# Another order of the loads and splits in the head of a hybrid attention layer, with the pool input one tile later

**Profiler page.** One profiled execution on the slowest core, in us unless ns is written; L12 is line 12 of the kernel. 1 busy time (PEld: TensorE's weight loads), 2 busy tenths in 40 slices (PEclk: granted clock), 3 DMA queues, 4 the chain that ended last, 5 costly groups with the idle time before them and its releaser, 6 DMA issues.

```text
span 606.8 us, 8690 instructions; the slowest of 8 cores (597.2 to 606.8 us)
## 1 busy us (share of the span) xinstructions
PE 589.3 (97%) x3496; PEld 523.5 (86%) x3496; DVE 370.0 (61%) x539; ACT 309.4 (51%) x507; POOL 36.4 (6%) x83
## 2 busy tenths in 40 slices
PE   6999889999999999999999999999999999999996
PEld 5888688888888888898998999988998998998994
DVE  3577645755666648857946876656664644645624
ACT  4676531433455454676764663645644535435322
POOL 0004010100000010000000110000000100000001
PEclk8999889999999999999999999999999999999999
DMA  7997415232233230134557374351475365465301
GB/s 186 321 275 231 126 42 161 77 140 77 72 109 113 75 122 26 65 104 176 154 212 261 139 263 155 104 208 55 170 269 201 140 214 201 149 222 185 139 0 70
DMA packets 26456, 91.16 MB, mean 150 GB/s; under 512 B 7952, under 2 KB 8976, under 8 KB 19632
## 3 DMA queue, kind: packets, MB, share of 16 engines
q1 hardware_dynamic: 26416, 90.60, 44.1%
HBM read 89.54 MB, written 1.05 MB: 149 GB/s over the span
## 4 chain that ended last, share of the span: by engine, by line
PE 86%; SPq 6%; DMA 3%; DVE 2%; ACT 1%; issue 1%; DVEq 0%; POOLq 0%; POOL 0%; ACTq 0%
PE banks L151 25%; PE banks L153 25%; PE banks L152 25%; PE banks L1495 4%; DMA x_raw<-in_xT 3%; PE banks L1485 2%; PE banks L1475 2%; PE banks L1476 2%; SPq L446 1%; SPq L482 1%; SPq L472 1%; PE banks L1452 1%; DVE w_lo L975 1%; ACT q L657 1%; PE banks L1632 0%
## 5 line engine op out<-in xcount | busy, mean ns | idle before, releaser
L1243 DVE TENSOR_TENSOR ring_lo<-raws,ring_hi 128x2048 fp32r<-128x2048 f32 x52 | 117.6, 2288 | 33.0 <-ACT ring_hi L743 33.0
L151 PE MATMUL banks<-w_lo,x_hi 128*128 128x512 f32 x256 | 103.4, 404 | 4.6 <-DVE w_lo L975 4.5
L152 PE MATMUL banks<-w_hi,x_hi 128*128 128x512 f32 x256 | 101.1, 395 | 0.0
L153 PE MATMUL banks<-w_hi,x_lo 128*128 128x512 f32 x256 | 101.1, 395 | 0.0
L743 ACT ACTIVATE ring_hi<-raws 128x2048 fp32r<-128x2048 f32 x52 | 97.8, 1914 | 4.7 <-DMA raws<-in_stream 2.6
L151 PE MATMUL banks<-hT_lo,ring_hi 128*128 128x256 f32 x304 | 86.0, 283 | 0.0
L153 PE MATMUL banks<-hT_hi,ring_lo 128*128 128x256 f32 x304 | 86.0, 283 | 0.0
L152 PE MATMUL banks<-hT_hi,ring_hi 128*128 128x256 f32 x304 | 86.0, 283 | 0.0
L151 PEld LDWEIGHTS banks<-w_lo,x_hi 128*128 128x128 f32 x256 | 49.1, 192 | 14.6 <-issue 5.0
L152 PEld LDWEIGHTS banks<-hT_hi,ring_hi 128*128 128x128 f32 x304 | 58.3, 192 | 0.6
L151 PEld LDWEIGHTS banks<-hT_lo,ring_hi 128*128 128x128 f32 x304 | 58.3, 192 | 0.5
(11 more groups left out here) (219 smaller groups left out, 1155.4 us busy)
## 6 DMA issues: line engine op xcount, KB each, us to landing
raws<-in_stream SPq DMA_DIRECT2D x52, 1024.0 KB, 6.0
x_raw<-in_xT SPq DMA_DIRECT2D x16, 512.0 KB, 4.9
x_row<-in_x SPq DMA_DIRECT2D x16, 512.0 KB, 4.9
keys_raw<-in_w_in SPq DMA_DIRECT2D x12, 512.0 KB, 11.1
keys_raw<-in_w_in SPq DMA_DIRECT2D x8, 256.0 KB, 9.4
own_raw<-in_own_xT SPq DMA_DIRECT2D x4, 288.0 KB, 12.7
own_rows<-in_own_x SPq DMA_DIRECT2D x1, 1024.0 KB, 11.6
x_row<-in_mem SPq DMA_DIRECT2D x2, 512.0 KB, 3.2
```

The lines of the kernel that those rows point to most:

```text
L151: pe.matmul(out, w_hi, x_lo, start=start, stop=False)
L152: pe.matmul(out, w_hi, x_hi, start=False, stop=False)
L153: return pe.matmul(out, w_lo, x_hi, start=False, stop=stop)
L1243: dve.tensor_tensor(ring_lo[ring_slot(j)], raws[raw_slot(j)], f32(ring_hi[ring_slot(j)]), ALU.subtract).then_inc(ring_lo_done, 1)
```

**Starting point.**

| | us |
|---|---|
| median of 3 runs | 608.79 (605.39 to 609.53) |
| the profiled execution, its own time | 608.56 |
| its span on the slowest core, and on all cores | 606.8; 597.2 to 606.8 |
| TensorE busy | 589.3 (97%) |
| VectorE / ScalarE busy | 370.0 (61%) / 309.4 (51%) |
| tenths of TensorE busy, first 8 of 40 slices | 6 9 9 9 8 8 9 9 |
| mean busy share of the DMA engines, tenths, first 8 slices | 7 9 9 7 4 1 5 2 |
| GB/s, first 8 slices | 186 321 275 231 126 42 161 77 |

**Reference program.**

```python
h = _rmsnorm(x, norm_mix_pre)                      # x: 1 x 2048 x 1024, f32
proj = h @ w_in                                    # w_in: 1024 x 2048: q, k, v, u of 512 columns each
q, k = _rope(q, cos, sin), _rope(k, cos, sin)      # 4 heads x 2 components x 64
a = softmax(q1 k1) - lam * softmax(q2 k2)          # causal, per block of 128 queries
o_attn = _rmsnorm(a @ v, subln_gain) * (1 - lam_init)
o_pool = _multiscale_pool(u, pool_w, pool_scale)   # causal window means of 2, 4, 8, 16 tokens, minus u, times pool_w
x = x + _rmsnorm(concat([o_attn, o_pool]) @ w_out, norm_mix_post)
m = _rmsnorm(mem, norm_mem)                        # 256 memory rows, cross attention, 4 heads x 256
x = x + _rmsnorm(cross_attention(_rmsnorm(x, norm_cross_pre) @ w_cq, m @ w_ckv) @ w_co, norm_cross_post)
z = square(relu(_rmsnorm(x, norm_mlp_pre) @ w_up)) @ w_down
return x + _rmsnorm(z, norm_mlp_post)
```

**Modification.** The head now loads block 0 of the key weights first, then half a tile of `x` for token tile 0, the gain and half a tile for token tile 1, and goes on in halves; the key projections of tiles 0 and 1 alternate block by block. The value weights are loaded ahead of the first row tile, tile 2 ahead of the core's own tokens, and tile 4 ahead of the weights of the pool input. ScalarE splits tile 2 while token tile 0 is worked on; in tile 3 VectorE rotates the queries with no split of the pool input's weights ahead of them. `pool_input` comes after tile 4 instead of tile 3, and what follows from it (window sums, means, pool product and its split) moves a tile with it. The query weights are loaded once the key weights are split, where they waited for the split of the value weights. There are 20 warm-up matmuls instead of 14. In HBM, `w_in` is laid out so that each block of 128 features x 512 columns is one piece of 256 KB; before, a partition's 8 blocks lay side by side, and a block was 128 runs of 2 KB, 16 KB apart.

```diff
@@ -50,7 +50,7 @@
 
 
 W_K, W_V, W_Q, W_U = range(4)
-Q_AFTER, U_AFTER = 2, 3
+Q_AFTER, U_AFTER = 2, 4
 ROTATIONS = [("k", t) for t in range(Q_AFTER + 1)] + [("q", 0), ("q", 1)] + [("k", t) for t in range(Q_AFTER + 1, TILES)]
 ROTATION = {what: n for n, what in enumerate(ROTATIONS)}
 
@@ -101,9 +101,14 @@
 VALUE_STEPS = [(h, r, n) for r in range(2) for h in range(HEADS) for n in range(CHUNKS[r])]
 VS = {step: n for n, step in enumerate(VALUE_STEPS)}
 A_STEPS = VS[0, 1, 0]
-WARM_UP = 14
+WARM_UP = 20
 TAIL = TILES - 3
 FIRST_GAP = 8
+
+
+def x_half(t, n):
+
+    return 2 * n + t + 1 if t < 2 else 2 * t + n + 1
 
 
 def first_chunk(i):
@@ -341,6 +346,7 @@
         qT_mm, q_hi_done, q_lo_done = sem("qT_mm"), sem("q_hi_done"), sem("q_lo_done")
         kT_mm, k_hi_done, k_lo_done = sem("kT_mm"), sem("k_hi_done"), sem("k_lo_done")
         x_raw_in, x_raw_1_in, x_row_in = sem("x_raw_in"), sem("x_raw_1_in"), sem("x_row_in")
+        x_half_in = [sem(f"x_half_in{t}") for t in range(2)]
         tables_in = [sem(f"tables_in{b}") for b in range(2)]
         x_hi_done, x_lo_done, v_copied = sem("x_hi_done"), sem("x_lo_done"), sem("v_copied")
         pool_in, u_scaled, window_step = sem("pool_in"), sem("u_scaled"), sem("window_step")
@@ -440,15 +446,22 @@
             def _(sp):
                 def w_load(what):
                     if what > W_V:
-                        sp.wait_ge(w_lo_done, KD * what)
+                        sp.wait_ge(w_lo_done, KD * (W_K + 1 if what == W_Q else W_Q + 1))
                     for n in range(KD // 2):
                         ks = slice(2 * n, 2 * n + 2)
-                        sp.dma_start(w_raw[what][:, ks], a["w_in"][what][:, ks]).then_inc(w_in[n], 16)
+                        sp.dma_start(w_raw[what][:, ks], a["w_in"][what][ks].rearrange("k p n -> p k n")).then_inc(w_in[n], 16)
 
                 def tile_load(t):
-                    if t > 1:
-                        sp.wait_ge(x_lo_done, 2 * t)
-                    sp.dma_start(raw_rows(t), a["xT"][t]).then_inc(x_raw_1_in if t == 1 else x_raw_in, 16)
+                    sp.wait_ge(x_lo_done, 2 * t)
+                    sp.dma_start(raw_rows(t), a["xT"][t]).then_inc(x_raw_in, 16)
+
+                def half_load(t, n):
+                    ks = X_HALVES[n]
+                    landed = (x_raw_1_in if t else x_raw_in) if n else x_half_in[t]
+                    sp.dma_start(raw_rows(t)[:, ks], a["xT"][t][:, ks]).then_inc(landed, 16)
+
+                def first_w_load(k):
+                    sp.dma_start(w_raw[W_K][:, k], a["w_in"][W_K][k]).then_inc(first_w_in[k], 16)
 
                 def table_load(t):
                     if t >= 2:
@@ -464,15 +477,20 @@
                     sp.dma_start(x_row, rows).then_inc(x_row_in, 16)
 
 
+                first_w_load(0)
+                half_load(0, 0)
                 sp.dma_start(gain_mix_pre[:], a["norm_mix_pre"]).then_inc(gain_in, 16)
-                tile_load(0)
-                for k in range(KD):
-                    if k == KD // 2:
-                        tile_load(1)
-                    sp.dma_start(w_raw[W_K][:, k], a["w_in"][W_K][:, k]).then_inc(first_w_in[k], 16)
+                half_load(1, 0)
+                for k in range(1, KD // 2):
+                    first_w_load(k)
+                half_load(0, 1)
+                half_load(1, 1)
+                for k in range(KD // 2, KD):
+                    first_w_load(k)
+                w_load(W_V)
                 row_load(("key", 0))
                 table_load(0)
-                w_load(W_V)
+                tile_load(2)
                 for n in range(4):
                     ks = slice(2 * n, 2 * n + 2)
                     sp.dma_start(own_raw[:, ks], a["own_xT"][:, ks]).then_inc(own_in[n], 16)
@@ -482,21 +500,22 @@
                     sp.dma_start(dst, a[name]).then_inc(small_in, 16)
                 row_load(("key", 1))
                 table_load(1)
-                tile_load(2)
                 w_load(W_Q)
                 row_load(("key", 2))
                 table_load(2)
+                tile_load(3)
                 sp.dma_start(own_rows[:, 0:2], a["own_x"].rearrange("(t p) n -> p t n", p=P)).then_inc(own_rows_in, 16)
                 sp.dma_start(own_rows[:2 * HALO, 2], a["halo_x"]).then_inc(own_rows_in, 16)
-                tile_load(3)
-                w_load(W_U)
                 row_load(("key", 3))
                 table_load(3)
+                tile_load(4)
+                w_load(W_U)
                 for n, name in enumerate(("lambda_q1", "lambda_k1", "lambda_q2", "lambda_k2")):
                     sp.dma_start(lam_in[:, n], a[name].partition_broadcast(P)).then_inc(lam_in_done, 16)
                 sp.dma_start(sub_gain[:], a["subln_gain"].partition_broadcast(P)).then_inc(lam_in_done, 16)
                 for t in range(4, TILES):
-                    tile_load(t)
+                    if t > 4:
+                        tile_load(t)
                     row_load(("key", t))
                     table_load(t)
                     if t == U_AFTER + 2:
@@ -634,17 +653,18 @@
                     act.wait_ge(x_row_in, 16 * (KEY_ROWS.index(what) + 1))
                     square(STAT[what], x_row, x_row)
 
+                def x_split_half(t, n):
+                    ks = X_HALVES[n]
+                    act.activation(x_hi[x_buffer(t)][:, ks], raw_rows(t)[:, ks], ACT.Copy).then_inc(x_hi_done, 1)
+
                 def x_split(t):
-                    if t == 1:
-                        act.wait_ge(x_raw_1_in, 16)
-                    else:
-                        act.wait_ge(x_raw_in, 16 * max(t, 1))
+                    act.wait_ge(x_raw_in, 16 * t)
                     if t == TILES - 1:
                         act.wait_ge(scores_mm, A_CHUNKS)
-                    elif t >= 2:
+                    else:
                         act.wait_ge(v_mm, t - 1)
-                    for ks in X_HALVES:
-                        act.activation(x_hi[x_buffer(t)][:, ks], raw_rows(t)[:, ks], ACT.Copy).then_inc(x_hi_done, 1)
+                    for n in range(2):
+                        x_split_half(t, n)
 
                 def q_high(r):
 
@@ -745,23 +765,38 @@
 
                 act.wait_ge(const_done, 1)
                 act.activation(minus_half[:], ones[:, :HEADS], ACT.Copy, scale=-0.5).then_inc(const_done, 1)
-                x_split(0)
+                act.wait_ge(x_half_in[0], 16)
+                x_split_half(0, 0)
                 act.wait_ge(gain_in, 16)
-                w_split(W_K, range(KD // 2))
-                x_split(1)
+                w_split(W_K, (0,))
+                act.wait_ge(x_half_in[1], 16)
+                x_split_half(1, 0)
+                w_split(W_K, range(1, KD // 2))
+                act.wait_ge(x_raw_in, 16)
+                x_split_half(0, 1)
+                act.wait_ge(x_raw_1_in, 16)
+                x_split_half(1, 1)
                 w_split(W_K, range(KD // 2, KD))
+                w_split(W_V)
                 row_square(("key", 0))
-                w_split(W_V)
                 for t in range(TAIL):
                     if t == Q_AFTER:
                         w_split(W_Q)
                         row_square(("key", t))
+                    if t == Q_AFTER + 1:
+                        row_square(("key", t))
                     if t == U_AFTER:
                         w_split(W_U)
-                        row_square(("key", t))
-                    if 1 <= t:
+                    if t == U_AFTER + 4:
+                        act.wait_ge(y_mm, 1)
+                        for g in range(GROUPS):
+                            done = act.activation(y_hi[:, g], ps[:, 6 + g // 2, g % 2 * TOK:(g % 2 + 1) * TOK],
+                                                  ACT.Copy, scale=pool_scale[:, g:g + 1])
+                        done.then_inc(y_hi_done, 1)
+                    if 2 <= t:
                         x_split(t + 1)
                     if t == Q_AFTER + 1:
+                        k_high(t - 1)
                         for r in range(2):
                             q_high(r)
                     if Q_AFTER < t:
@@ -770,7 +805,7 @@
                         act.wait_ge(spread_mm, 1)
                         act.activation(own_rstd_b, ps[:, SPREAD_BANK, :OWN], ACT.Copy).then_inc(spread_copied, 1)
                         act.wait_ge(small_in, 16 * 7)
-                    if 1 <= t:
+                    if 1 <= t and t != Q_AFTER + 1:
                         k_high(t - 1)
                     if t == 1:
                         for n in range(4):
@@ -784,21 +819,16 @@
                     if t == 6:
                         act.wait_ge(lam_step, 2)
                         act.activation(lam_exp[:], lam_dot[:], ACT.Exp).then_inc(lam_exp_done, 1)
-                    if t == 5:
+                    if t == U_AFTER + 2:
                         act.wait_ge(pool_in, 32)
                         act.activation(pw_hi, pw_raw, ACT.Copy).then_inc(pw_hi_done, 1)
```

(101 more changed lines are left out.)

**Effect.** New time over old: 0.9851, so faster.

| | before | after |
|---|---|---|
| median, us | 608.26 (605.39 to 609.53) | 599.4 (598.6 to 600.13) |
| ratio, after to before | | 0.9851, 95% interval 0.9816 to 0.9886 |
| the profiled execution: fastest to slowest core, us | 597.2 to 606.8 | 593.2 to 596.5 |
| mean of its 8 cores, us | 601.8 | 595.5 |

The change makes the kernel 1.5% faster, 8.9 us by the medians. The slowest core gains 10.3 us and the mean core 6.3 us, because the cores now lie closer together. One of the four runs of the kernel after was disturbed on one die: it counts in the median of 599.4 us but not in the range and the ratio, and the median of the other three, 598.7 us, is the figure to set against the experiments.

What follows compares the result with a forecast made beforehand. TensorE was taken to bound the kernel (97% busy). Head 1.8 + 2, tile 3 4.5 + 2, less 1 for new waits, made 9.3 us: 608.8 to 599.5 us, predicted between 595 and 604 us.

Steps and rivals of the forecast that it cites:

- Tile 3, first step: In tile 3, TensorE's waits for the rotated queries (2.6 us) and their low part (1.9 us) go away: 4.5 us gained.
- Tile 3, second step: In tile 3, the low clock costs 2.4 us (0.08 and 0.16 of 10 us), of which 2 us is counted as gained.
- The start, first step: In the head, 20 warm-up matmuls at 0.445 us end near 9.9 us with the first key block split: 1.8 us gained.
- The start, second step: In the head, no idle stretch after the warm-up brings the clock up early: 2 of 2.7 us counted as gained.
- New waits of 1 us for the value weights: Value weights are wanted 4 us earlier while the DMA engines are full from 15 to 20 us: 1 us lost.
- The way to the other side: Head stays load-bound and gains nothing; pool work ahead of the first scores stalls TensorE: 615 us; slower by over 1%, 0.04.

**Why the prediction was right, and which of its steps missed.**

**Main cause.** The gain comes from the pool input moving one token tile later. Before, it stood in the same tile as the rotation of the queries: VectorE split its weights ahead of that rotation, and it wanted the queries' low part at once. TensorE stopped twice, for 2.6 and 1.9 us on the slowest core, and its granted clock then read 0.92, 0.84 and 0.90 from 60 to 90 us. With the pool input a tile later and the old head kept, the kernel took 601.1 us (ratio 0.9906, interval 0.9877 to 0.9934); with everything of the change but the pool input in its old place it took 606.3 us, against 607.1 us before (0.9992, interval 0.9974 to 1.001). The whole change took 599.4 us against 608.3 us. The run of 601.1 us also kept the earlier load of tile 4, ahead of the pool input's weights, and the rotation with no weight split ahead of it; by themselves, with the pool input in its old place, these two gave nothing (607.4 us against 607.9 us, ratio 0.9994). It kept the new places of the queries' splits as well, which no run tries alone.

**The total** was forecast as 599.5 us and came out at 599.4 us (the median of its three fastest runs is 598.7 us). That is nearer than its parts deserve, and the closeness is luck: the clock term of tile 3 was too small, and the start was built on a matmul time that did not hold. On the traced slowest core the head gave 2.3 us (forecast 2.8) and the stretch around tile 3 gave 8.2 us (forecast 6.5), 10.45 us together; the two traced executions lie 9.9 us apart by their own times (608.56 and 598.68 us) and the medians of all runs 8.9 us.

**Tile 3, first step: both waits go away (4.5 us).** Right. No wait of either kind is in the trace after, on any core. Neither half of the repair is enough: with the rotation alone moved ahead of the weight split the kernel took 608.6 us (ratio 1.0016), since the wait for the low part grew from 1.9 to 5.0 us on the slowest core; with tile 4 loaded ahead of the weights as well it took 607.4 us (0.9994), with 2.1 to 3.4 us of that wait left.

**Tile 3, second step: 2 us for the low clock.** Too small. The forecast read the clock up to 80 us. It was 0.90 from 80 to 90 us too (core 1, kernel before; the clock is the third number from the end):

```profile
80.00:90.00 10.00, 10.00 (x70) 10.00 (x70) 3.14 (x5) 1.91 (x4) 1.31 (x2) 0.90 0.07 20
```

So the loss on the slowest core was about 0.8 + 1.6 + 1.0 = 3.4 us, and 3.4 + 4.5 = 7.9 us is close to the 8.2 us (51.45 to 43.30) by which the stretch from the transpose of tile 2's keys to that of tile 4's got shorter. By the Trainium skill, TensorE: Matmul & The Clock Gate, section "Wait — 56ns, not 53.3ns?", matmuls of 512 columns start 426.7 ns apart at the lower level and 215.7 ns apart at the upper one. The traces here agree at the lower level (0.42 to 0.43 us) and show 0.23 us at the upper one, so a matmul of this kernel costs 0.2 us more in a slow stretch.

**The start, first step: the first real matmul at 9.9 us, for 1.8 us.** Wrong in size and in reason. The forecast gave each of 20 warm-up matmuls the 0.445 us of the 14 before; all 20 took 6.88 us, and real work began at 7.61 us, 4.1 us earlier. Both figures are of the slowest core, and it is not a typical one here: its 14 warm-up matmuls took the longest of the eight cores before (6.23 us, 4.99 to 5.94 us on the others), and in the mean of the cores real work began 2.6 us earlier (at 8.4 instead of 11.0 us). The longer warm-up is not what did it: with 14 warm-up matmuls and all else of the change real work began at 8.0 us in the mean, after an idle stretch of 0.5 to 3.4 us, and the kernel took 598.4 us, no more than with 20. The new order of the loads and splits did.

**The start, second step: with no idle stretch the clock comes up early and stays (2 us).** Right about the clock on seven of eight cores: from 10 to 20 us it was 1.00 on them, where it had been 0.66 to 0.83. Core 1, the slowest, was the exception. There the clock was up when real work began, but TensorE then waited 1.45 us for half a token tile and 0.65 us for a weight block, and from about 12.5 to 15.5 us ran at the lower level; its mean clock from 10 to 20 us was 0.83, a loss of 1.7 us. What failed is that the clock's gain would be kept. From the first real matmul to the transpose of tile 2's keys TensorE waited 0.2 us in the mean of the cores before and 2.0 us after, and this stretch took 47.4 us before and 47.9 us after. By these numbers the clock gave about 1.3 us, an estimate, and the waits took 1.8. So the head's gain is the earlier first matmul less 0.5 us: 2.1 us in the mean of all cores, and 2.3 us of 4.1 on core 1. The forecast's net for the head was 1.8 + 2 - 1 = 2.8 us.

**New waits of 1 us for the value weights.** Too small, and mostly at another place. In the mean the waits grew by 1.8 us. On core 1 the new waits were 2.1 us for token tile 1 and for key weights; value weights were waited for on two cores only, 0.7 us on core 0 and 0.2 us on core 7.

**The sum of head and tile 3.** The forecast added them as if each stood alone. They don't add up that way. With the new head and the pool input in its old place TensorE came to tile 3 about 2.5 us earlier, and all of it went into longer waits for the rotated queries (5.4 us on the slowest core): there the pool input's weights were still requested at 49 us and landed at 61 us, and the rotation stood behind their split. Only with tile 3 repaired does the head count. Then it is worth 1.7 to 2.7 us (601.1 us with the old head, 599.4 or, without its slowest run, 598.7 with the new one, 598.4 with the new one and 14 warm-up matmuls); the intervals of these ratios overlap, so this size is less certain than that of tile 3.

**The way to the other side** (the pool work stalling TensorE anew ahead of the first scores) did not happen: core 1's longest wait from 20 to 110 us is 0.2 us, from 110 to 200 us it has none, and behind that its waits are those of before (0.9 and 0.7 us).

**One thing that the forecast had no term for.** It read one core, the slowest. On the eight cores the stretch around tile 3 took 44.0 to 51.5 us before and 43.3 us on each after. Part of the 8.9 us is this levelling: the slowest core gained 10.3 us, the mean core 6.3 us. The lines of the two extreme cores before (span, mean clock), and then of the kernel after:

```profile
core 0: 597.2 us, clock 0.993
core 1: 606.8 us, clock 0.987
```

```profile
core 1: 596.5 us, clock 0.994
...
core 4: 593.2 us, clock 0.998
```

How slow a core was before goes with the landing of tile 4. ScalarE had its split ahead of the queries' high part, and stood still for it (timeline of core 1, kernel before):

```profile
70.87 1.15 ACT L647 ACTIVATE x_hi<-x_raw 128x512 fp32r<-128x512 f32 x2 [6.49 <-DMA x_raw<-in_xT]
71.93 0.58 ACT L657 ACTIVATE q<-banks 64x512 fp32r<-64x512 f32 x1
```

The load was issued at 57.57 and landed 13.3 us later, where the median for its kind is 4.9 us. On the four cores where ScalarE waited 5.6 to 7.9 us for it, the stretch around tile 3 took 48.6 to 51.5 us; on the four where it waited 1.6 to 3.1 us, 44.0 to 45.3 us. That is a match over eight cores, no test of the cause. With the rotation first and tile 4 loaded ahead of the pool input's weights ScalarE waited for tile 4 on no core, and the stretch still took 45.7 to 49.3 us; so the landing of tile 4 is at most a part of it. By the Trainium skill, DMA: Bandwidth & Descriptors, section "Queues, rings and completion order", each DMA engine consumes the descriptors of a ring in ring order. That fits a load that is taken up only behind those issued ahead of it, here the pool input's weights and several small ones; no row here shows that order itself, and which of them held tile 4 up was not measured.

**Left open.** Whether the layout of `w_in` matters: with the old layout and all else of the change the kernel took 599.9 us (ratio 0.9890, interval 0.9860 to 0.9920), not to be told from 599.4, though the one execution traced had its first 60 us as slow as before. How much of the 601.1 us is due to the later pool input by itself: no run moves it and leaves the load of tile 4 and the splits of the queries where they were. Why the low clock set in on some cores and not on others after waits of like length was not tried.

**What to carry to other kernels.**

Where one engine's work for a later consumer (here a weight split) stands in program order ahead of work that the bottleneck wants now, giving the consumer one more tile of slack, with the loads and splits around it in matching order, repaired both waits at once; moving a single operation or a single load moved the wait to the next link. A head start is worth only what the next fixed point lets through, so find that point (here a load that comes at the same time whatever TensorE does) before adding gains up. A clock that comes up early gives little where the engine then waits for loads and splits: in the head the waits grew by 1.8 us, more than the clock gave. With the time of the slowest core as the metric, compare the same stretch on all cores: a spread of 44 to 51 us in equal work says more than the wait list of one core, and in the head the slowest core was the one whose clock fell, which the other seven did not show.

**What the runs showed of the hardware that was not expected.**

- Clock in the warm-up: before, 14 warm-up matmuls took 4.99 to 6.23 us on the eight cores, and after, 20 took 6.72 to 7.62 us. Twenty at the 0.445 us of the slowest 14 would take 8.9 us, so the clock rose within the 20 on every core.
- The clock behind the warm-up went with its length: from 10 to 20 us it was 1.00 on seven of eight cores with 20 warm-up matmuls and on three of eight with 14, all else equal, and the kernel was no slower with 14 (598.4 us).
- On core 1 two short waits (1.45 and 0.65 us) within the first 12 us were followed by about 3 us at the lower level. On core 2 of the same execution waits of 1.18 and 0.63 us at the same places were not: its clock from 10 to 20 us was 1.00.
- Equal programs on eight cores differ: the same load of tile 4 held ScalarE up for 1.6 to 7.9 us, core by core, in the kernel before.
